# First layer of a transformer block pair: cosine and sine tables of the state space, and ten weight splits, moved from VectorE to GpSimd

## The diff under test

The VectorE instructions that build `e_cos` and `e_sin` are gone; GpSimd builds both tables in `turn_tables`, right after its memsets, and signals `tables`, for which VectorE waits ahead of `ssm(0)`. The low halves of strips 10 to 19 are made by GpSimd after the tables, in order, in front of strips 20 and 21, which it made before.

```diff
@@ -208,6 +208,7 @@
         e_K = L(4, LC - 1, P)
+        e_cos_at = L.at
         e_cos = L(SG, NB)
 ...
@@ -217,6 +218,8 @@
         e_p = L(24, SG)
+        e_turn = L(2, SG)
+        e_turn_sq = L(3, SG)
         e_pw = L(2, LC - 1, SG)
 ...
@@ -230,6 +233,8 @@
         e_tmp = L(2, SG * 48)
+        e_spin = [key_at[:, :, :, :].rearrange("p a b c -> p (a b c)").bitcast(F32),
+                  gate2[:, :, :, :].rearrange("p a b c -> p (a b c)").bitcast(F32)]
         L.at = e_mark
 ...
@@ -333,6 +338,7 @@
         roots = sem("roots")
+        tables = sem("tables")
         diag_ready = sem("diag_ready")
 ...
@@ -1866,37 +1872,6 @@
-                def double(old, new):
-                    ch.add(tt(p(4), old[0], old[0], ALU.mult))
-                    ch.add(tt(p(5), old[1], old[1], ALU.mult))
-                    ch.link(tt(p(6), old[0], old[1], ALU.mult))
-                    ch.add(tt(new[0], p(4), p(5), ALU.subtract))
-                    ch.add(ve.tensor_scalar(new[1], p(6), 2.0, None, ALU.mult))
-                ch.add(ve.memset(e_cos[:, :, 0:1], 1.0))
-                ch.add(ve.memset(e_sin[:, :, 0:1], 0.0))
-                double((p(10), p(9)), (p(19), p(20)))
-                ch.wait()
-                double((p(19), p(20)), (p(19), p(20)))
-                ch.wait()
-                def turns(n):
-                    bcos, bsin = bc(p(19), 2, [P, SG, n]), bc(p(20), 2, [P, SG, n])
-                    t0 = e_tmp[:, 0, 0:SG * n].rearrange("p (a b) -> p a b", a=SG)
-                    t1 = e_tmp[:, 1, 0:SG * n].rearrange("p (a b) -> p a b", a=SG)
-                    old_c, old_s = e_cos[:, :, 0:n], e_sin[:, :, 0:n]
-                    new_c, new_s = e_cos[:, :, n:2 * n], e_sin[:, :, n:2 * n]
-                    ch.add(tt(t0, old_s, bsin, ALU.mult))
-                    ch.add(tt(t1, old_s, bcos, ALU.mult))
-                    ch.add(tt(new_c, old_c, bcos, ALU.mult))
-                    ch.link(tt(new_s, old_c, bsin, ALU.mult))
-                    ch.add(tt(new_c, new_c, t0, ALU.subtract))
-                    ch.add(tt(new_s, new_s, t1, ALU.add))
-                    if 2 * n < NB:
-                        double((p(19), p(20)), (p(19), p(20)))
-                    ch.wait()
 ...
@@ -1923,23 +1898,17 @@
-                turns(1)
-                turns(2)
                 low(9)
-                turns(4)
                 head_norm(1, e_qk, [(c, prm("q_norm")) for c in range(4)] + [(4, prm("k_norm"))], 1)
-                turns(8)
                 small_wait(ve, "const")
                 scores_in(0)
-                turns(16)
                 scores_in(1)
-                low(10)
-                turns(32)
 ...
                         ve.wait_ge(x_out, 4)
+                        ve.wait_ge(tables, 1)
                     else:
 ...
@@ -1983,27 +1952,21 @@
                 ssm(0)
-                low(11)
                 ssm(1)
 ...
                        hT_hi[:, EVEN_SLOTS[j], :].bitcast(F32), ALU.subtract).then_inc(mix_low, 1)
-                low(12)
                 ssm(2)
 ...
                 y_rest(0)
-                low(AT[("even", "out", 3)])
                 ssm(3)
-                low(AT[("even", "glu", 0)])
                 y(2)
 ...
                 y_rest(1)
-                low(AT[("even", "glu", 1)])
                 y_rest(2)
                 y_rest(3)
-                low(AT[("even", "out", 4)])
 ...
@@ -2021,10 +1984,7 @@
                 gated_low(2)
-                low(AT[("even", "out", 5)])
                 gated_low(3)
-                low(AT[("even", "out", 6)])
-                low(AT[("even", "out", 7)])
 ...
@@ -2548,6 +2508,44 @@
+            def turn_tables():
+                tt = po.tensor_tensor
+                turn, sq = e_turn, e_turn_sq
+                both = arena[:, e_cos_at:e_cos_at + 2 * SG * NB].rearrange("p (a c b) -> p a c b", a=2, c=SG)
+                wide = lambda a, n: a.unsqueeze(1).unsqueeze(3).broadcast_to([P, 2, SG, n])
+                def double(old):
+                    ch.add(tt(sq[:, 0:2, :], old, old, ALU.mult))
+                    ch.link(tt(sq[:, 2, :], old[:, 0, :], old[:, 1, :], ALU.mult))
+                    ch.add(tt(turn[:, 0, :], sq[:, 0, :], sq[:, 1, :], ALU.subtract))
+                    ch.link(tt(turn[:, 1, :], sq[:, 2, :], sq[:, 2, :], ALU.add))
+                ch.add(po.memset(both[:, 0, :, 0:1], 1.0))
+                ch.add(po.memset(both[:, 1, :, 0:1], 0.0))
+                po.wait_ge(prm_act, 4)
+                ch.add(po.tensor_copy(turn[:, 0, :], e_p[:, 10, :]))
+                ch.link(po.tensor_copy(turn[:, 1, :], e_p[:, 9, :]))
+                double(turn)
+                double(turn)
+                n = 1
+                while n < NB:
+                    old, new = both[:, :, :, 0:n], both[:, :, :, n:2 * n]
+                    spin = [a[:, 0:SG * n].rearrange("p (c b) -> p c b", c=SG) for a in e_spin]
+                    ch.add(tt(new, old, wide(turn[:, 0, :], n), ALU.mult))
+                    sine = turn[:, 1, :].unsqueeze(2).broadcast_to([P, SG, n])
+                    ch.add(tt(spin[0], old[:, 0], sine, ALU.mult))
+                    ch.link(tt(spin[1], old[:, 1], sine, ALU.mult))
+                    ch.add(tt(new[:, 0], new[:, 0], spin[1], ALU.subtract))
+                    last = tt(new[:, 1], new[:, 1], spin[0], ALU.add)
+                    n *= 2
+                    if n < NB:
+                        ch.link(last)
+                        double(turn)
+                    else:
+                        ch.wait()
+                        last.then_inc(tables, 1)
 ...
@@ -2555,8 +2553,9 @@
-            po.wait_ge(low_ready, AT[("mlp0", "gate", 0)])
-            lows(("mlp0", "gate", 0), ("mlp0", "up", 0))
+            turn_tables()
+            po.wait_ge(low_ready, AT[("even", "out", 0)])
+            lows(("even", "out", 0), ("mlp0", "up", 0))
 ...
             lows(("odd", "v", 0), ("odd", "v", 7))
```

## The program it belongs to

```python
proj = rmsnorm(x, even_norm) @ even_w_in                 # q, k, v, u
o_attn = swa_sink_attention(q, k, v, sinks)
# s5_mixer(u): 32 groups of 16 channels, 64 complex states each
lam = exp(a_re*dt) * (cos(a_im*dt) + 1j*sin(a_im*dt))
h   = associative_scan(h[t] = lam*h[t-1] + B_bar u[t])   # complex
y   = gelu(Re(C h) + d_skip*u)
o_ssm = y * sigmoid(y @ w_glu + b_glu)
x = x + concat([o_attn, o_ssm]) @ even_w_out
x = x + (silu(hn @ w_gate) * (hn @ w_up)) @ w_down       # hn = rmsnorm(x)
```

## Baseline

| | before |
|---|---|
| median of 3 runs | 1588.44 us |
| profiled execution's span | 1589.6 us |
| TensorE busy | 1542.5 us (97%) |
| VectorE busy | 1193.6 us (75%) |
| ScalarE busy | 863.2 us (54%) |
| GpSimd busy | 263.7 us (17%) |
| VectorE busy, 20 to 120 us | 90.4 of 100 us |
| TensorE busy, 60 to 100 us | 31.3 of 40 us |

### Its profile

The page is one execution under the profiler, slowest core; times in us unless marked ns, Lnnn a source line. Parts: engine busy times, 40 slices in busy tenths (PEclk is TensorE's granted clock), DMA queues, the critical chain, the costliest instruction groups (busy, mean ns, idle before and its releaser), DMA issues.

```text
span 1589.6 us, 30962 instructions
## 1 busy us (share of the span) xinstructions
PE 1542.5 (97%) x10555; PEld 1359.0 (85%) x10555; DVE 1193.6 (75%) x2322; ACT 863.2 (54%) x1323; POOL 263.7 (17%) x110
## 2 busy tenths in 40 slices
PE   7899999999999999999999999999999999999998
PEld 6777888899878887898899999988888888878887
DVE  7987888725788887666599853499999999975555
ACT  7765444568754445755556566455555444444553
POOL 2001000165100001100468856500000000000000
PEclk9999999999999999999999999999999999999999
DMA  6134565533465555423445555555554555555554
GB/s 226 54 101 162 188 191 192 185 133 120 146 200 187 187 194 172 146 93 107 172 160 173 172 186 183 187 171 172 172 172 161 176 173 177 172 172 195 190 196 146
DMA packets 72557, 264.67 MB, mean 167 GB/s; under 512 B 8080, under 2 KB 8336, under 8 KB 72112
## 3 DMA queue, kind: packets, MB, share of 16 engines
q1 hardware_dynamic: 71744, 261.00, 49.7%
q10 hardware_dynamic: 752, 2.83, 0.5%
HBM read 262.75 MB, written 1.05 MB: 166 GB/s over the span
## 4 chain that ended last, share of the span: by engine, by line
PE 86%; DVE 3%; ACT 2%; issue 1%; DMA 0%; ACTq 0%; DVEq 0%; SPq 0%
PE ps L550 17%; PE ps L639 11%; PE ps L640 10%; PE ps L651 10%; PE ps L554 9%; PE ps L538 7%; PE ps L542 6%; PE ps L539 6%; PE ps L1085 2%; PE ps L584 1%; PE ps L586 1%; PE ps L592 1%; DVE arena L1687 1%; DVE w_lo L1687 1%; ACT w_hi L1176 1%
## 5 line engine op out<-in xcount | busy, mean ns | idle before, releaser
L1176 ACT ACTIVATE w_hi<-ring 128x1024 fp32r<-128x1024 f32 x489 | 515.8, 1057 | 338.0 <-PE ps L651 206.7
L1687 DVE TENSOR_TENSOR w_lo<-ring,w_hi 128x1024 fp32r<-128x1024 f32 x388 | 473.1, 1220 | 95.3 <-ACT w_hi L1176 81.1
L2544 POOL TENSOR_TENSOR w_lo<-ring,w_hi 128x1024 fp32r<-128x1024 f32 x101 | 255.1, 2537 | 751.3 <-DVE w_lo L1687 379.6
L550 PE MATMUL ps<-hT,w_hi 128*128 128x512 f32 x1216 | 308.9, 395 | 3.5 <-DVE hT L1725 2.6
L639 PE MATMUL ps<-w_hi,halves_hi 128*128 128x512 f32 x688 | 271.5, 395 | 2.5 <-DVE w_lo L1687 1.9
L640 PE MATMUL ps<-w_hi,halves_lo 128*128 128x512 f32 x688 | 268.7, 391 | 0.0
L550 PEld LDWEIGHTS ps<-hT,w_hi 128*128 128x128 f32 x1216 | 220.8, 189 | 47.7 <-issue 3.0
L538 PE MATMUL ps<-hT,w_hi 128*128 128x256 f32 x984 | 247.7, 289 | 6.1 <-DVE hT L1725 4.0
L539 PE MATMUL ps<-hT,w_hi 128*128 128x256 f32 x984 | 243.2, 284 | 0.0
L538 PEld LDWEIGHTS ps<-hT,w_hi 128*128 128x128 f32 x984 | 189.8, 193 | 11.3 <-issue 7.7
L539 PEld LDWEIGHTS ps<-hT,w_hi 128*128 128x128 f32 x984 | 190.1, 193 | 0.0
(11 more groups left out here) (301 smaller groups left out, 1587.9 us busy)
## 6 DMA issues: line engine op xcount, KB each, us to landing
ring<-in_strips SPq DMA_DIRECT2D x489, 512.0 KB, 3.4
const<-in_const SPq DMA_DIRECT2D x1, 1352.0 KB, 11.5
x_s<-in_x SPq DMA_DIRECT2D x2, 512.0 KB, 4.3
arena<-in_rel ACTq DMA_DIRECT2D x1, 1024.0 KB, 5.7
arena<-in_keys ACTq DMA_DIRECT2D x1, 1024.0 KB, 6.7
out<-x_s SPq DMA_DIRECT2D x4, 256.0 KB, 2.3
arena<-in_ssm_bc SPq DMA_DIRECT2D x1, 512.0 KB, 6.6
arena<-in_ssm_b SPq DMA_DIRECT2D x1, 512.0 KB, 7.8
```

Of the source, the lines that this page charges most:

```text
L550: pe.matmul(bank, w[0][:, c * P:(c + 1) * P], hT[:, c].rearrange("p s t -> p (s t)"), start=c == 0, stop=False, skip_group_check=True)
L1176: sc.activation(w_hi[:, n % RING, :], ring[:, n % RING, :], ACT.Copy).then_inc(high_ready, 1)
L1687: return ve.tensor_tensor(o, a, b, op)
L2544: po.tensor_tensor(w_lo[:, n % RING, :], ring[:, n % RING, :], w_hi[:, n % RING, :].bitcast(F32), ALU.subtract).then_inc(low_ready, 1)
```

## Measured

Run time went up by 1.1%.

The kernel became slower: 1605.76 us (median of 4 runs, 1603.8 to 1606.39) against 1587.83 us (4 runs, 1585.86 to 1589.16), ratio 1.0112, 95% interval 1.0100 to 1.0124. That is 17.9 us, where 0.2 us less was forecast.

What follows compares the result with a forecast made beforehand. The change acts in the even layer, up to about 122 us; the rest is bound by TensorE and only shifts. 1588.4 - 2.4 + 2.2 = 1588.2 us, range 1584.3 to 1592.0.

Steps and rivals of the forecast that it cites:

- the strongest way to slower: Even layer, 20 to 45 us: GpSimd's table work slows VectorE; 5 us of delay reaching TensorE gives 1593 us; slower 0.19.
- TensorE is busy without a gap up to 60 us, so this part can't start earlier.: Even layer up to about 60 us: TensorE has no gap, and ScalarE's first softmax exponentials waited only 0.29 us for VectorE.
- Only 2.4 us of the 25 taken from VectorE are on the path.: Even layer: VectorE is relieved of about 25 us, but only 2.4 us of that shortens the path.
- 1.8 us for the tables: ScalarE's scaling waits 1.98 us for VectorE's reciprocal, delayed by tables; it and everything after move up about 1.8 us.
- 0.6 for the low halves: The low half ahead of the third scan adds about 0.6 us of gain, until TensorE's own strips hold it.
- Serial low halves at the layer's end cost 2.2 us, by way of strip 21's load.: GpSimd needs some 4.9 us for strips 17 and 18, VectorE 2.7; strip 21's load and the MLP start 2.2 us later.
- The tables are done long before the first scan.: Even layer: GpSimd was expected to have the tables done long before the first scan near 69 us.

## Afterwards

### Why the prediction was wrong

**The main cause.** GpSimd's reads of SBUF hold up VectorE's instructions with two SBUF inputs, and by the operands in its timeline about four fifths of VectorE's busy time from 20 to 120 us is of that kind. The number that shows it: with GpSimd given the same steps in this layer, but only writing (called the write-only run from here on), the kernel took 1591.51 us against 1605.76, and VectorE's busy time for the same 2239 instructions was 1170.5 us against 1188.4. The other way round, the kernel before with idle GpSimd subtractions beside it, which no result used, went from 1587.18 to 1601.76 us.

The Trainium skill, SBUF — State Buffer, section "Who interferes with whom", states this: a VectorE instruction with two SBUF inputs contends with a GpSimd instruction that reads SBUF, not with one that only writes it. The runs agree on both halves (2.76 us for a scan beside a reading low half, 0.69 beside memsets).

**The step that failed.** The prediction's sum, 2.4 us gained and 2.2 us lost, took VectorE's remaining instructions at their old lengths. The hold-up stood in it only as the strongest way to slower: 5 us, between 20 and 45 us, priced by one 768-column subtraction that had taken 1.47 instead of 0.96 us. So the mechanism was named, and for that first stretch even the size came out: from the first products to the query norm the changed kernel took 29.5 us and the write-only one 24.5, 5.0 us less (whether by luck, one row behind the price can't tell). What was missing is the second stretch. From the third scan stage to strip 17's high half the changed kernel lost another 7.7 us (30.1 against 22.4), because the low halves of strips 13 to 16 fall exactly on the third and fourth scan stages, which are on the path: TensorE waited 5.0 us for the last of them. The prediction never laid GpSimd's new places over VectorE's instructions there. One mildly stretched instruction doesn't show what a held one can lose, either: the wait for the end of GpSimd's instruction, 2.4 us, however short it is itself. Ten steps of 64 columns went from 1.48 to 5.85 us with the low halves alone moved.

**"TensorE is busy without a gap up to 60 us, so this part can't start earlier."** Nearly right: before, it waited 0.97 us at 54.4 us and 0.79 us at 56.9 us for VectorE. But it can start later, and did: the changed kernel has waits of 1.25 and 2.53 us for VectorE's low halves at 40 and 46 us.

**"Only 2.4 us of the 25 taken from VectorE are on the path."** Right in the sum: up to strip 17's high half the write-only kernel needs 84.7 us from the first products, the kernel before 86.9, 2.2 us more. Its parts were other than forecast (1.8 us for the tables, 0.6 for the low halves). With the tables left out altogether the scaling did come 1.8 us earlier, 38.8 instead of 40.6 us after the first products, but 0.8 us of it was left at strip 17. The change could bring almost nothing even without the hold-up.

**"Serial low halves at the layer's end cost 2.2 us, by way of strip 21's load."** Right in size, partly by luck: from strip 17's high half to the residual addition it was 7.59 us before and 9.52 after, 1.9 us more. But strip 21's high half came only 1.2 us later after strip 17's (9.67 against 8.47 us). The chain that ended last ran through GpSimd's third low half straight to TensorE's matmuls.

**"The tables are done long before the first scan."** Right in the outcome: they were ready at 57.5 us and the scan stage began at 75.9. They took 43 us of GpSimd's time, though, held up in their turn: steps of 16 columns took 0.22 us alone and up to 1.29 us beside VectorE.

**What the sum leaves.** In the layer: 1.5 us up to the first products, 3.2 to the third scan stage, 7.4 to strip 17, 1.9 at the end, together 14.0. The 1.5 us can't be put down to the hold-up: with the low halves alone moved, when GpSimd does nothing new before 52 us, the first products begin at 27.26 us too, against 25.82 before. In that trace TensorE's clock is granted at 0.71 between 16 and 20 us, in that of the changed kernel at 0.65, in that of before at 1.00. The other 4 us of the 17.9 between the medians are not located by the one trace of each kernel.

### What to carry to other kernels

- Before moving work to an idle GpSimd, list what VectorE runs at that time by the place of its inputs. Two-input SBUF work beside a reading GpSimd runs in turns, not in parallel, and a short VectorE instruction on the path can wait for a whole 2.4 us GpSimd instruction; work with one of its inputs in PSUM kept its length here.
- A hold-up shows as busy time, not as a wait. Add up the busy time that the moved instructions had, and compare with what the engine's total really fell by (23 against 5 us here).
- Ask first what is gained if the helper is free of charge: a run that leaves the work out answers it (0.8 us here, for about 12 us of work).

### What else the runs showed

TensorE's granted clock was lower in the kernels with hold-ups: a mean of 0.988 to 0.989 in the four runs of the changed kernel, 0.991 to 0.995 in the write-only one, 0.992 to 0.997 in the later runs of the kernel before. Windows of the kernel after and then of the write-only one (window: length, busy us of TensorE, weight loads, VectorE, ScalarE, GpSimd, clock, DMA share, GB/s):

```profile
80.00:100.00 20.00, 17.19 (x217) 14.84 (x217) 14.71 (x30) 12.62 (x31) 0.78 (x1) 0.82 0.01 2
100.00:120.00 20.00, 13.41 (x185) 11.38 (x184) 16.61 (x19) 7.06 (x11) 9.03 (x4) 0.91 0.32 106
```

```profile
80.00:100.00 20.00, 17.23 (x283) 14.53 (x284) 17.71 (x37) 11.00 (x24) 5.25 (x6) 1.00 0.08 25
100.00:120.00 20.00, 19.10 (x163) 15.56 (x161) 7.00 (x16) 12.82 (x22) 12.68 (x15) 1.00 0.32 110
```

Between 100 and 120 us TensorE waits for the held scan stages in the changed kernel (13.41 us busy) and is granted 0.91, against 19.10 us and 1.00 in the write-only one. In steps of 5 us, it is busy for 0.16 us from 110 to 115, and the clock from 115 to 120 is 0.72. The rows from 80 to 100 us don't show the same work: the changed kernel is some 5 us behind there. The write-only one has its fall earlier (0.74 and 0.58 from 70 to 80 us, after TensorE waited 5.34 us for ScalarE, up to 74.4 us), and the kernel before has it too (0.78 and 0.54). In the changed kernel it stands between 75 and 95 us and is longer (0.68, 0.63, 0.71, 0.95).

The runs of one kernel spread with it: with the low halves alone moved, spans of 1598.5, 1603.8, 1606.1 and 1606.7 us came with mean clocks of 0.990, 0.988, 0.985 and 0.984. The clock has two levels, 1.2 and 2.4 GHz, so by my estimate a mean 0.006 lower over 1600 us is about 19 us more at the lower level. Whether the waits alone bring it down was not tested. How much of the 17.9 us goes by way of the clock was not separated.
